# Low part of the biases and of three weight pieces on VectorE in place of GpSimd, ahead of an expert loop

### What does this kernel compute?

```python
h = rms_norm(x, moe_pre_g) * (1.0 + scale2) + shift2
logits = h @ w_router + b_router
top_val, top_idx = lax.top_k(logits, 4)
gate = softmax(top_val)
# tokens sorted by expert, in blocks of 128 rows; for each block xblk of expert e:
hg = xblk @ w_gu[e] + b_gu[e]
gt = minimum(hg[:, :1024], 7.0); up = clip(hg[:, 1024:], -7.0, 7.0)
yb = ((up + 1.0) * gt * sigmoid(gt * 1.702)) @ w_down[e] + b_down[e]
y = segment_sum(yb * gate, token)
x = x + gate2 * rms_norm(y, moe_post_g)
```

### What was edited?

The subtractions that GpSimd did between router and experts are done by VectorE: the biases right after the gates are worked out, ahead of the wait for the ranks; pieces 3 to 5 after the tables, ahead of pieces 6 and 7. GpSimd goes from its memset of `xg` to the wait for the tables.

```diff
@@ VectorE
             step(dve.reciprocal(exinv[:, :], exsum[:, :]))
             step(dve.tensor_tensor(gates[:, :, :], ex[:, :, :], ...))
 
+            dve.wait_ge(bias_hi, 3)
+            dve.tensor_tensor(bias[EXPERTS:2 * EXPERTS, :], bst[EXPERTS:2 * EXPERTS, :], bias[EXPERTS:2 * EXPERTS, :].bitcast(F32),
+                              ALU.subtract).then_inc(bias_ready, 1)
             dve.wait_ge(rank_mm, 1)
@@ VectorE, after the tables
-            dve.wait_ge(c_lo, NS + POOL_LO.stop)
-            for q in range(POOL_LO.stop, 8):
+            for q in range(POOL_LO.start, 8):
                 c_lo_part(0, q)
             for h in range(2):
                 xe_low(0, h)
@@ GpSimd
-            pool.wait_ge(bias_hi, 3)
-            pool.tensor_tensor(bias[EXPERTS:2 * EXPERTS, :], bst[EXPERTS:2 * EXPERTS, :], bias[EXPERTS:2 * EXPERTS, :].bitcast(F32),
-                               ALU.subtract).then_inc(bias_ready, 1)
-            pool.wait_ge(bias_ready, 1)
-            for q in POOL_LO:
-                pool.wait_ge(c_hi, q + 1)
-                pool.wait_ge(c_lo, NS + q)
-                pool.tensor_tensor(csplit[:, q, 1, :], craw[SPLITS[q]], csplit[:, q, 0, :].bitcast(F32), ALU.subtract).then_inc(c_lo, 1)
-            pool.wait_ge(c_lo, NS + POOL_LO.stop)
             pool.wait_ge(tokens_ready, 2)
             gather(0, 0)
```

### Where does the old version spend its time?

How to read it: one execution, slowest core, us unless ns; L and a number is a source line. 1 busy time by engine, 2 the same in 40 slices (tenths; PEclk the granted TensorE clock), 3 DMA queues, 4 the chain that set the end, 5 groups by cost and what they waited for, 6 DMA issues and landing times.

```text
span 2001.6 us, 24941 instructions
## 1 busy us (share of the span) xinstructions
PE 1883.0 (94%) x7830; PEld 1422.3 (71%) x7830; DVE 1591.1 (79%) x1824; ACT 1013.2 (51%) x1303; POOL 246.5 (12%) x324
## 2 busy tenths in 40 slices
PE   3999999999995699999999999999999999999991
PEld 3888888877783577777777777777777777777770
DVE  5888888887787777877887887787788778778875
ACT  3322222234524456656655665665566566566552
POOL 0000000000041211211121121111111111111110
PEclk7999999999998799999999999999999999999996
DMA  7223323244586378998998898899899889989975
GB/s 276 81 88 106 104 84 104 69 142 127 180 285 216 110 293 329 343 357 319 340 352 329 326 347 336 327 346 360 326 335 350 340 334 342 359 325 338 359 266 211
DMA packets 273774, 528.51 MB, mean 264 GB/s; under 512 B 15647, under 2 KB 107807, under 8 KB 254731
## 3 DMA queue, kind: packets, MB, share of 16 engines
q1 hardware_dynamic: 259628, 494.52, 67.8%
q0 software_dynamic: 14112, 33.58, 4.7%
HBM read 524.37 MB, written 21.50 MB: 273 GB/s over the span
## 4 chain that ended last, share of the span: by engine, by line
PE 87%; DVE 7%; DMA 3%; ACT 2%; issue 1%; SPq 0%; POOL 0%; DVEq 0%; ACTq 0%; POOLq 0%
PE ps L1544 46%; PE ps L1536 11%; PE ps L1383 7%; PE ps L1385 7%; PE ps L1384 7%; PE ps L1550 3%; PE ps L1558 2%; PE ps L1564 2%; DVE acc L779 1%; DVE rows L920 1%; DMA prow<-in_cf_conv_dram 1%; DMA x<-in_x_dram 1%; DMA ada_ring<-in_ada_w_dram 1%; DMA yt<-y_rows 1%; DVE split L768 1%
## 5 line engine op out<-in xcount | busy, mean ns | idle before, releaser
L1038 DVE TENSOR_TENSOR csplit<-craw,csplit 128x1024 fp32r<-128x1024 f32 x657 | 763.8, 1219 | 61.9 <-ACT csplit L623 61.9
L1544 PE MATMUL ps<-csplit,xe 128*128 128x512 f32 x2772 | 659.8, 395 | 0.0
L623 ACT ACTIVATE csplit<-craw 128x1024 fp32r<-128x1024 f32 x660 | 647.9, 1061 | 7.2 <-DMA craw<-in_w_gu_dram 3.8
L1544 PEld LDWEIGHTS ps<-csplit,xe 128*128 128x128 f32 x2772 | 515.1, 189 | 128.0 <-issue 12.7
L1544 PE MATMUL ps<-csplit,ae 128*128 128x512 f32 x1188 | 289.0, 396 | 0.0
L1544 PEld LDWEIGHTS ps<-csplit,ae 128*128 128x128 f32 x1188 | 218.3, 188 | 56.3 <-issue 12.0
L1383 PE MATMUL ps<-hT,split 128*128 128x512 f32 x576 | 227.3, 395 | 2.5 <-DVE hT L794 2.5
L1384 PE MATMUL ps<-hT,split 128*128 128x512 f32 x576 | 225.0, 391 | 0.0
L1385 PE MATMUL ps<-hT,split 128*128 128x512 f32 x576 | 224.8, 390 | 0.0
L814 DVE SCALAR_TENSOR_TENSOR cv<-v,pcol,cv 128x512 f32<-128x512 f32 x240 | 180.3, 751 | 7.3
L1117 DVE TENSOR_TENSOR ae<-ps,ae 128x512 fp32r<-128x512 f32 x66 | 45.7, 692 | 155.9 <-ACT ae_w L671 155.9
(11 more groups left out here) (246 smaller groups left out, 1753.4 us busy)
## 6 DMA issues: line engine op xcount, KB each, us to landing
craw<-in_w_gu_dram SPq DMA_DIRECT2D x264, 1024.0 KB, 7.3
craw<-in_w_down_dram SPq DMA_DIRECT2D x132, 1024.0 KB, 10.2
raw<-in_w_in_dram SPq DMA_DIRECT2D x72, 512.0 KB, 3.9
ada_ring<-in_ada_w_dram POOLq DMA_DIRECT2D x32, 512.0 KB, 5.3
ada<-in_ada_w_dram SPq DMA_DIRECT2D x8, 1024.0 KB, 22.9
yt<-y_rows SPq DMA_DIRECT2D x8, 1024.0 KB, 12.4
raw<-in_sc_out_dram SPq DMA_DIRECT2D x8, 512.0 KB, 4.9
raw<-in_cf_out_dram SPq DMA_DIRECT2D x8, 512.0 KB, 3.6
```

The costliest lines, as they stand in the source:

```text
L623: act.activation(csplit[:, q % SPLIT_RING, 0, :], craw[c % RAW_RING], ACT.Copy).then_inc(c_hi, 1)
L1038: dve.tensor_tensor(csplit[:, q % SPLIT_RING, 1, :], craw[c % RAW_RING], csplit[:, q % SPLIT_RING, 0, :].bitcast(F32), ALU.subtract).then_ ...
L1544: last = pe.matmul(ps[:, b + u, :], stand[:, a, k, :], csplit[:, s, w, u * HALF:(u + 1) * HALF], start=False, stop=(end and a == 1))
```

### How long did it take before?

| what | us |
|---|---|
| median of 3 runs (lowest, highest) | 2004.64 (2003.86, 2004.65) |
| span of the profiled execution, first to last instruction | 2001.6 |
| PE busy / VectorE busy / GpSimd busy in the span | 1883.0 / 1591.1 / 246.5 |
| VectorE starts `picked` (line 1075) at | 657.46 |
| VectorE starts the first token mark `hots` (line 1090) at | 660.79 |
| VectorE ends the last of the expert tables and codes (line 1108) at | 676.18 |
| TensorE works out the ranks (lines 1510, 1511), from / to | 655.24 / 656.56 |
| TensorE's bias matmul of the first expert (line 1550), from / to | 680.47 / 681.69 |
| TensorE starts the first weight piece of the experts (line 1544) at | 681.62 |
| one 128x16 operation of VectorE (`rank`, line 1082, at 660.37) | 0.18 |

### What was expected?

TensorE, never resting in the experts, was taken as the bound, so an earlier loop start moves the end equally. Token marks 7.7 us earlier less 1.1 lost gave 6.6 us, so 1998.0 us, range 1996.0 to 2001.0.

### What happened to the run time?

About level: a run takes 0.36% less time than it did.

The kernel after takes 1996.51 us (median of 5 runs, 1996.18 to 1997.58) against 2004.19 us for the kernel before beside it (median of 5 runs, 2003.38 to 2004.65). The ratio is 0.9964 with a 95% interval of 0.9953 to 0.9974: faster by 7.7 us, with an uncertainty of some 2 us either way. The prediction was 1998.0 us, with 1996.0 to 2001.0.

A forecast was written before the change was run, and what follows sets the result against it.

The forecast's parts named there:

- The saving in the router steps: VectorE's router steps before the experts: negation 6.1 us, additions about 2.2, gates 1.9, first step some 0.8; about 11.0 saved.
- The bias subtraction on VectorE: Added on VectorE before the token marks: estimated 3.3 us for 3072 elements, with the rank matmuls (1.3 us) beneath it.
- The token marks: On VectorE, after the router steps: they start about 7.7 us earlier, and tables and gather with them.
- waiting for the low part of the tokens: After the tables: five pieces make it 1.6 us later against the gather; bias matmuls hide about 0.5, loss 1.1.
- The sum to the first weight piece: Up to the experts' start: 7.7 us gained less 1.1 lost, 6.6 us in all.
- all of it would reach the end: Expert loop: TensorE is busy 1180.00 of 1180 us, so moving the loop's start moves its end by the same amount.
- one way to a slower end: Weight loads held up by raw slots of pieces 3 to 5, freed some 10 us later: about 2010 us, thought unlikely.
- the nine that the prediction counted on: First expert's weights: nine of the 12 pairs are in place early, so a hold-up of the loads is unlikely.

### Why was the prediction right, and which sizes were off?

The main cause of the gain is that VectorE and GpSimd no longer block one another on the way to the experts. While GpSimd subtracted, several of VectorE's small operations stood still: a negation of 512 values took 6.28 us and ended with GpSimd's instruction; without it, it takes 0.17. A subtraction on GpSimd whose result nobody reads, put into the changed kernel, brought the block back (negation 4.93 us, until that instruction ended) and with it most of the time (2002.24 us, a ratio to the kernel before of 0.9992 where the changed kernel has 0.9964). So it was the running of the instruction that cost, not a wait for its result.

Point by point:

- The saving in the router steps was forecast as 11.0 us. It is 11.1: negation 6.11, three additions 2.19, gates 1.95, the first comparison of the ranks 0.84 (1.01 to 0.17).
- The bias subtraction on VectorE was forecast as 3.3 us from operations of 512 and 1024 elements (0.69 and 1.18 us; a straight line through them gives only 3.1 for 3072). It takes 3.35, with the rank matmuls beneath it. The token marks start 7.72 us earlier, forecast 7.7.
- VectorE now subtracts five weight pieces in place of two after the tables. That was forecast to make TensorE lose 1.1 us waiting for the low part of the tokens, and that wait is 1.03. From the issue of the gather to TensorE's first weight piece it was 7.39 us and is 8.66, a loss of 1.27: most of the rest lies in the gather itself (4.32 to 4.50 us from its issue to TensorE's transposes), which the prediction left out.
- Not foreseen is 0.43 us gained between the first token mark and the gather (13.44 to 13.01). Of it 0.34 lies in TensorE's table matmuls (10.80 to 10.46); why they were shorter is open. This gain and the longer gather were both left out of the sum and partly cancel, which is luck.
- The sum to the first weight piece was forecast as 6.6 us and is 6.88 in the traces. That all of it would reach the end is borne out but for 0.15 us: from the second expert to the end of the expert loop, both take 1235.3 us, and TensorE is busy in 1180.00 of 1180 us there; the first expert takes 0.20 us longer than before. The medians differ by 7.7 us, with an interval of about 5.2 to 9.4; the runs can't tell 6.6 from 7.7, and the traces speak for a value near 7.
- The prediction named one way to a slower end: that the raw memory of the three pieces comes free some 10 us later and holds up the weight loads. It does come later: the three pieces are subtracted between 669.74 and about 673.2, where GpSimd was done at 659.89. The two weight loads that wait for it are issued at 670.97 and 673.24, where it was 654.93 and 659.91, that is 13 to 16 us later; seven pairs of the first expert's weights, and not the nine that the prediction counted on, are loaded or under way before that. But the lag is made up within the first expert: the last of its twelve pairs is issued 7.93 us after TensorE's first weight piece in both kernels (689.55 before, 684.15 after), and TensorE waits for nothing in 676 to 1950 but the 1.0 us named above.

Moving one half alone brought less than half in the traces: TensorE's first weight piece came 2.62 us earlier with only the biases moved and 2.45 with only the three pieces moved, where both together bring 6.88. Those kernels took 2001.50 and 2000.86 us; the expected gains of 3.9 and 3.8 us were not met by the medians, but lie within the intervals (0.6 to 4.4 and 1.0 to 4.8 us, by the ratios). With the biases moved alone, GpSimd's pieces start earlier and run into VectorE's bias subtraction, which takes 5.40 us in place of 3.35.

That an instruction of GpSimd and one of VectorE exclude each other for their whole length is what the Trainium skill states on the page SBUF — State Buffer, section Who interferes with whom: the two share one pair of ports as an exclusive lock, taken by a VectorE operation with two inputs in SBUF (against a GpSimd instruction that reads) or in a two-port mode, while one with a single input outside those modes does not contend. The traces agree: during a GpSimd piece the reduction `rank` keeps its 0.69 us, and the gates, with two inputs, took 2.12 in place of 0.17. The negation has a single input and was held up all the same, even by a memset on GpSimd (2.27 us); by that rule it ran in a two-port mode, which no trace shows.

### What carries over to other kernels?

As these runs show, an instruction on an otherwise idle GpSimd need not be free when VectorE is on the critical path: look for tiny VectorE operations that last microseconds and end together with a GpSimd instruction, and price them by the same operation where GpSimd is idle. Here 3.35 us on VectorE in place of 6.64 on GpSimd was a gain even where VectorE has no time to spare, since it had been standing still for those 6 us anyway. If only part of such work is moved, check what the remaining part will run into.

### What did the runs show of the hardware that was not expected?

The block can last over several instructions. In the kernel after, a copy of 128 values on GpSimd, 0.18 us otherwise, starts at 672.20 in the midst of VectorE's five weight subtractions and takes 3.34 us: it ends at 675.54, just behind the fifth (675.49), although two boundaries between subtractions lay in between. It showed the same in the kernel with the three pieces alone moved (3.63 us, to 682.31, the five ending at 682.26). With two subtractions in that place the copy did not meet them and took 0.18 us. The two operations behind the five, which read one of their inputs from PSUM, did not hold it up. Here it delays only the second expert's gather, which has time.
